# Hybrid encoder trunk: the convolution branch issued one step earlier, norm chains ahead of it, boundary columns of the gate scan, last down-projection pieces block by block, and layer 1's forward log difference moved to VectorE

**Trace summary.** One profiled execution on the slowest core, in us unless ns is written; L12 is line 12 of the kernel. 1 busy time (PEld: TensorE's weight loads), 2 busy tenths in 40 slices (PEclk: granted clock), 3 DMA queues, 4 the chain that ended last, 5 costly groups with the idle time before them and its releaser, 6 DMA issues.

```text
span 2003.7 us, 30243 instructions; the slowest of 8 cores (1999.2 to 2003.7 us)
## 1 busy us (share of the span) xinstructions
PE 1764.9 (88%) x10556; PEld 838.8 (42%) x10556; DVE 862.2 (43%) x1504; ACT 805.4 (40%) x1430; POOL 449.1 (22%) x588
## 2 busy tenths in 40 slices
PE   4676898898999999999988677778899999999996
PEld 1232444364444444444433234435444444444442
DVE  2345899466621211421144578844854121132213
ACT  3355787456411112111145588845842111131111
POOL 1011587420000000000022379964000000000000
PEclk9788898899999999999999889979999999999998
DMA  9342011147033356443645201110821443465343
GB/s 195 80 76 44 1 23 22 31 100 176 1 63 66 69 120 123 76 83 68 124 84 98 44 1 23 22 31 21 171 85 26 80 78 58 86 123 114 66 73 98
DMA packets 52660, 146.49 MB, mean 73 GB/s; under 512 B 5024, under 2 KB 15520, under 8 KB 50464
## 3 DMA queue, kind: packets, MB, share of 16 engines
q0 software_dynamic: 26000, 89.29, 26.7%
q1 hardware_dynamic: 26512, 55.26, 9.6%
HBM read 214.91 MB, written 18.91 MB: 117 GB/s over the span
## 4 chain that ended last, share of the span: by engine, by line
PE 71%; DVE 8%; issue 7%; ACT 7%; POOL 4%; DMA 2%; DVEq 0%; ACTq 0%; SPq 0%; POOLq 0%
PE ps L717 39%; PE ps L1166 15%; PE ps L1112 5%; ACT SCR L1187 4%; PE ps L751 3%; DVE hT L1545 2%; ACT mixT L1187 2%; PE ps L1085 2%; POOL SCR L517 1%; DVE SCR L1542 1%; PE ps L1089 1%; PE ps L1064 1%; PE ps L1046 1%; DVE SCR L1545 1%; DVE mixT L1545 1%
## 5 line engine op out<-in xcount | busy, mean ns | idle before, releaser
L717 PE MATMUL ps<-hT,WB 128*128 128x512 bf16 x4352 | 990.7, 387 | 62.5 <-DVE hT L1545 22.6
L717 PEld LDWEIGHTS ps<-hT,WB 128*128 128x128 bf16 x4352 | 424.1, 99 | 584.8 <-issue 114.7
L1187 ACT ACTIVATE SCR<-ps 128x512 f32<-128x512 f32 (+1 forms) x504 | 293.9, 593 | 615.3 <-PE ps L717 551.7
L1542 DVE TENSOR_TENSOR SCR<-SCR,ps 128x512 bf16<-128x512 f32 x176 | 121.1, 688 | 461.2 <-ACT SCR L1187 461.2
L1166 PE MATMUL ps<-SCR,WB 128*128 128x512 bf16 x1408 | 313.0, 379 | 0.0
L1187 ACT ACTIVATE SCR<-XT 128x512 bf16<-128x512 f32 x144 | 89.5, 630 | 356.9 <-DVE XT L1542 353.1
L1187 ACT ACTIVATE SCR<-SCR 128x512 f32<-128x512 f32 (+2 forms) x344 | 214.7, 644 | 31.9 <-POOL SCR L562 8.6
L1542 DVE TENSOR_TENSOR XT<-XT,ps 128x512 f32<-128x512 f32 x128 | 88.0, 688 | 316.6 <-PE ps L1166 268.1
L1166 PEld LDWEIGHTS ps<-SCR,WB 128*128 128x128 bf16 x1408 | 137.8, 98 | 166.1
L539 POOL DMA_DIRECT2D WB<-w_gu x44 | 31.5, 718 | 716.5 <-PE ps L717 520.1
L1112 PE MATMUL ps<-mixT,SCR 128*128 128x512 bf16 x512 | 120.3, 379 | 0.0
(11 more groups left out here) (115 smaller groups left out, 1577.6 us busy)
## 6 DMA issues: line engine op xcount, KB each, us to landing
WB<-w_gu POOLq DMA_DIRECT2D x44, 1024.0 KB, 9.3
WB<-w_dn POOLq DMA_DIRECT2D x32, 704.0 KB, 7.3
WB<-w_in POOLq DMA_DIRECT2D x14, 1024.0 KB, 10.5
mixT<-glu SPq DMA_DIRECT2D x32, 270.0 KB, 5.6
XT<-x SPq DMA_DIRECT2D x8, 1024.0 KB, 13.2
x_mid<-XT SPq DMA_DIRECT2D x32, 256.0 KB, 4.0
XT<-x_mid SPq DMA_DIRECT2D x8, 1024.0 KB, 12.3
out<-XT SPq DMA_DIRECT2D x32, 256.0 KB, 4.5
```

Of the source, the lines that this page charges most:

```text
L717: last = eng.matmul(bank[0:n, :], w[:, kc, c0:c0 + n], hT[:, kc, tb(blk)], start=kc == 0, stop=kc == KC - 1)
L1187: return eng.activation(out=out, in_=in_, func=func, **kw)
L1542: return eng.tensor_tensor(out=out, in0=a, in1=b, op=op)
```

**Starting point.**

| what | value |
|---|---|
| median of 3 runs | 2005.4 us (2005.19 to 2068.91) |
| the profiled execution itself | 2005.29 us, its slowest core's span 2003.7 us |
| the eight cores' spans | 1999.2 to 2003.7 us, mean granted clock 0.959 to 0.962 |
| TensorE matmul busy | 1764.9 us, 88% |
| VectorE, ScalarE, GpSimd busy | 862.2 us (43%), 805.4 us (40%), 449.1 us (22%) |
| GpSimd's 128x512 subtractions with BA/BBf and ENA/ENB as f32 or their bf16 product, 1180 to 1300 us | 18 take 24.2 us, mean 1343 ns |
| VectorE's 128x512 product inside XT, 1200 to 1300 us | 7 take 10.9 us, mean 1561 ns |
| two zero fills of Kbd inside step 16 of layer 0 (GpSimd, lines 631 and 633) | 3.53 and 3.51 us |
| bounds of the steps with a full recurrence, from the views | about 190 to 340 us (layer 0), 1140 to 1300 us (layer 1) |

**Task.**

```python
for l in range(2):
    h = rmsnorm(x, mix_norm_g[l])
    hq, hff, hfb, hi, hg, nq, nk, nv, ca, cg = split(h @ w_in[l])
    y_hg = hgrn2(hq, hff, hfb, hi, hg, lbs[l])     # forward + backward gated recurrence, chunks of 32
    y_na = neighbourhood_attention(nq, nk, nv, na_rpb[l])
    y_cv = conformer_conv(ca, cg, ...)             # GLU, depthwise conv of 31, LayerNorm, swish
    x = x + concat([y_hg, y_na, y_cv]) @ w_out[l]
    h = rmsnorm(x, ffn_norm_g[l])
    gt, up = split(h @ w_gate_up[l])
    x = x + (silu(gt) * up) @ w_down[l]
return rmsnorm(x, final_norm_g)

# in hgrn2, for each direction (forward is A, backward is B in the kernel):
f = lb + (1 - lb) * sigmoid(z);  k = (1 - lb) * sigmoid(-z)
b = cumsum(log f) in each chunk; q_in = q * exp(b); k_in = k * exp(-b)
# the kernel forms log f as ln(1 + lb*e^-z) - ln(1 + e^-z); lb is 0 in layer 0,
# so only layer 1 has the first term and a difference
```

**Change tried.**

- The convolution's projections, GLU, taps and LayerNorm of block b are issued one step earlier; the normalisation of the next input block (layer 0) stands ahead of them on ScalarE, VectorE and TensorE. The LayerNorm's sigmoid has a buffer for each half instead of one.
- The scan's input has a boundary column for each 128 tokens. It held 0, and half of the sum of logs was added as a bias in both exponentials that follow the scan. Now GpSimd's small operation writes -1/8 of each sum into that column ahead of the scan (the operation writes four columns), and the exponentials have no bias; the scan waits for it. The logs cover 512 columns instead of 516.
- In layer 1 the forward subtraction of the two logs runs on VectorE, just ahead of its scan; the backward one stays on GpSimd.
- The zero fills of Kbd move from step 16 to after the steps, ahead of those of Vbd; the scores of attention wait for K, the first use of Vbd for V.
- In the second half of the down projection the last four pieces (two output chunks x two blocks) run block by block instead of alternating, and the next norm of block 2 is started ahead of the last piece: five of its eight scalings stand before the last residual addition on VectorE.

```diff
+        DN = [[(fc, d2) for fc in range(KC) for d2 in range(2)] for half in range(2)]
+        DN[1][12:] = [(fc, d2) for d2 in range(2) for fc in (KC - 2, KC - 1)]
...
     def gate_difference(l, d, n, B, EN):                     # GpSimd
-        if l and 0 <= n < 16:
+        if l and d == "B" and 0 <= n < 16:
...
-    def middle(l, d, n):
+    def middle(l, d, n, B):
...
-        if l:
-            tt(src, src, sm(s + 2 + n % 2), ALU.subtract).then_inc(*h_pool.by((l, "d" + d, n)))
-            pool.wait_ge(h_pool, (l, "d" + d, n))
-        eng.tensor_scalar(out=mk_ap(small, c + n % 2, [[2, 2]]), in0=sm(56, 2), scalar1=src, scalar2=None,
-                          op0=ALU.mult).then_inc(*h_pool.by((l, "r" + d, n)))
+        src = mk_ap(small, s + n % 2, [[0, 4]])
+        out = c4(B[n % 2], 0 if d == "A" else 128, 129)
+        if l:
+            eng.tensor_scalar(out=out, in0=src, scalar1=sm(s + 2 + n % 2), scalar2=-0.125, op0=ALU.subtract,
+                              op1=ALU.mult).then_inc(*h_pool.by((l, "r" + d, n)))
+        else:
+            eng.tensor_scalar(out=out, in0=src, scalar1=-0.125, scalar2=None,
+                              op0=ALU.mult).then_inc(*h_pool.by((l, "r" + d, n)))
...
     def scan(l, d, n, B, C):                                 # VectorE
-        dve.wait_ge(*((h_pool, (l, "b" + d, n)) if l else (h_act, (l, "ln" + d, n))))
+        if l and d == "A":
+            dve.wait_ge(h_act, (l, "lnA", n))
+            b = t4(B[n % 2], 1, 128)
+            tt(b, b, t4(ENA, 1, 128), ALU.subtract).then_inc(*h_dve.by((l, "bA", n)))
+            dve.wait_ge(h_dve, (l, "bA", n))
+        elif l:
+            dve.wait_ge(h_pool, (l, "bB", n))
+        dve.wait_ge(h_pool, (l, "r" + d, n))
...
     def step(l, i):                                          # GpSimd
-        if i == 16:
-            pool.wait_ge(h_pe, (l, "o1", 11))
-            eng.memset(Kbd[0:64, :, :, 64:128], 0.0).then_inc(*a_pool.by((l, "K0")))
-            pool.wait_ge(a_pool, (l, "K0"))
-            eng.memset(Kbd[64:128, :, :, 0:64], 0.0).then_inc(*a_pool.by((l, "K")))
-            pool.wait_ge(a_pool, (l, "K"))
...
     def ffn(l):                                              # VectorE, end of the down projection
         tt(xs, xs, PS[4 + m % 2][:], ALU.add).then_inc(*f_add.by((l, half, fc, d2)))
-    for b in (2, 3):
-        for kc in range(KC):
-            next_normed(l, b, kc)
+        if half and n == 14:
+            for kc in range(5):
+                next_normed(l, 2, kc)
+    for kc in range(5, KC):
+        next_normed(l, 2, kc)
+    for kc in range(KC):
+        next_normed(l, 3, kc)
...
     def step(l, i):                                          # TensorE
     if i == -2:
+        load_sum(l, 1)
         conv_proj(l, 0, 0)
         conv_proj(l, 0, 1)
-        load_sum(l, 1)
+        conv_proj(l, 1, 0)
+        conv_proj(l, 1, 1)
     elif i == -1:
-        conv_proj(l, 1, 1)
         for t in range(4):
             values(l, 0, t)
+            if t == 1:
+                load_sum(l, 2)
+        conv_proj(l, 2, 0)
+        conv_proj(l, 2, 1)
```

More of the change, by code:

```diff
@@ L240, in build_once @@
         var = mixF[:, 4832:5344]
-        csg = mixF[:, 5344:5856]
+        csg = [mixF[:, 5344:5856], SCRF[:, 3608:4120]]
         nrst = [mixF[:, 6656:7168], mixF[:, 7680:8192]]
@@ L354, in nsum @@
                 return [("nsum", b)] if l == 0 else []
[L356 to L362, removed]
+            found = nsum(0) + nsum(1) + conv(0, 0) + conv(0, 1) + conv(1, 0) + conv(1, 1)
+            found += [("v", 0, 0), ("v", 0, 1)] + nsum(2) + [("v", 0, 2), ("v", 0, 3)] + conv(2, 0) + conv(2, 1)
+            found += tap(0) + [("v", 1, 0), ("v", 1, 1)] + nsum(3) + [("mean", 0), ("v", 1, 2), ("sqs", 0), ("v", 1, 3)]
+            found += conv(3, 0) + conv(3, 1)
+            found += tap(1) + [("v", 2, 0), ("v", 2, 1), ("mean", 1), ("v", 2, 2), ("sqs", 1), ("v", 2, 3)]
+            found += tap(2) + [("v", 3, 0), ("v", 3, 1), ("mean", 2), ("v", 3, 2), ("sqs", 2), ("v", 3, 3)]
+            found += tap(3) + [("mean", 3), ("sqs", 3)]
             return found
@@ L542, in gate_difference @@
             def gate_difference(l, d, n, B, EN):
-                if l and 0 <= n < 16:
+                if l and d == "B" and 0 <= n < 16:
                     pool.wait_ge(h_act, (l, "ln" + d, n))
-                    tt(B[n % 2], B[n % 2], EN, ALU.subtract).then_inc(*h_pool.by((l, "b" + d, n)))
-            def middle(l, d, n):
+                    o = 1 if d == "A" else 0
+                    tt(t4(B[n % 2], o, 128), t4(B[n % 2], o, 128), t4(EN, o, 128), ALU.subtract).then_inc(*h_pool.by((l, "b" + d, n)))
+            def middle(l, d, n, B):
                 if not 0 <= n < 16:
                     return
-                c, s = (16, 48) if d == "A" else (20, 52)
-                src = sm(s + n % 2)
+                s = 48 if d == "A" else 52
                 pool.wait_ge(h_act, (l, "ln" + d, n))
[L555 to L558, removed]
+                src = mk_ap(small, s + n % 2, [[0, 4]])
+                out = c4(B[n % 2], 0 if d == "A" else 128, 129)
                 if l:
-                    tt(src, src, sm(s + 2 + n % 2), ALU.subtract).then_inc(*h_pool.by((l, "d" + d, n)))
-                    pool.wait_ge(h_pool, (l, "d" + d, n))
-                eng.tensor_scalar(out=mk_ap(small, c + n % 2, [[2, 2]]), in0=sm(56, 2), scalar1=src, scalar2=None,
-                                  op0=ALU.mult).then_inc(*h_pool.by((l, "r" + d, n)))
+                    eng.tensor_scalar(out=out, in0=src, scalar1=sm(s + 2 + n % 2), scalar2=-0.125, op0=ALU.subtract,
[3 more added lines that the diff above has]
+                                      op0=ALU.mult).then_inc(*h_pool.by((l, "r" + d, n)))
             def keys_forward(l, n):
@@ L638, in step @@
                 queries_backward(l, i - 3)
-                gate_difference(l, "A", i + 2, BA, ENA)
                 scaled_forward(l, i, 1)
                 scaled_forward(l, i, 2)
-                middle(l, "A", i + 2)
+                middle(l, "A", i + 2, BA)
                 scaled_forward(l, i, 3)
@@ L648, in step @@
                 scaled_backward(l, i - 3, 2)
-                middle(l, "B", i - 2)
+                middle(l, "B", i - 2, BBf)
             eng.memset(zpad, 0.0).then_inc(*misc.by("zpad"))
@@ L668, in pool_program @@
                     pool.wait_ge(kb_in, "in")
[L669 to L672, removed]
                 tt(dg, mk_ap(kb[:, B_CID:B_CID + 32], 0, [[0, 8], [0, 8], [1, 32]]),
@@ L679, in pool_program @@
                             pool.wait_ge(x_h, (2, KC - 1))
-                        for k in range(2):
-                            last = eng.memset(c4(BBf[k], 128, 129), 0.0)
-                        last.then_inc(*misc.by((l, "BB")))
                         fetch(("h", l, 1))
@@ L693, in pool_program @@
                 pool.wait_ge(h_dve, (l, "gB", 15))
[L694 to L697, removed]
+                pool.wait_ge(h_pool, (l, "xB", 15, 0))
+                for name, buf in (("K", Kbd), ("V", Vbd)):
+                    eng.memset(buf[0:64, :, :, 64:128], 0.0).then_inc(*a_pool.by((l, name + "0")))
+                    pool.wait_ge(a_pool, (l, name + "0"))
+                    eng.memset(buf[64:128, :, :, 0:64], 0.0).then_inc(*a_pool.by((l, name)))
+                    pool.wait_ge(a_pool, (l, name))
                 pool.wait_ge(h_pe, (l, "o", 15))
@@ L960, in step @@
                 gate_forward(l, i + 2)
[L961 to L970, removed]
+                if 0 <= i <= 2:
+                    taps(l, i)
+                if i == 3:
+                    conv_mean(l, 3)
                 output(l, i - 4)
@@ L973, in step @@
                 if i == 3:
-                    conv_sqs(l, 2)
+                    conv_sqs(l, 3)
                 if i >= 16:
@@ L981, in step @@
                 if i == -2:
+                    load_sum(l, 1)
                     conv_proj(l, 0, 0)
                     conv_proj(l, 0, 1)
-                    load_sum(l, 1)
+                    conv_proj(l, 1, 0)
+                    conv_proj(l, 1, 1)
                 elif i == -1:
-                    conv_proj(l, 1, 1)
                     for t in range(4):
                         values(l, 0, t)
-                    load_sum(l, 2)
-                elif i == 0:
+                        if t == 1:
+                            load_sum(l, 2)
+                    conv_proj(l, 2, 0)
                     conv_proj(l, 2, 1)
[L992 to L997, removed]
+                elif 0 <= i <= 2:
                     values(l, i + 1, 0)
                     values(l, i + 1, 1)
-                    conv_mean(l, i - 1)
+                    if i == 0:
+                        load_sum(l, 3)
+                    conv_mean(l, i)
                     values(l, i + 1, 2)
-                    conv_sqs(l, i - 1)
+                    conv_sqs(l, i)
                     values(l, i + 1, 3)
```

(145 more changed lines are left out.)

3 lines of the change are left out of this document (removed).

**Outcome.** Faster: a run takes 3.2% less time than it did.

The changed kernel takes 1940.1 us (median), against 2005.9 us; the ratio is 0.9677, with a 95% interval of 0.9655 to 0.9700: 3.2% faster, about 65 us. The profiled executions have spans of 2003.7 and 1936.3 us.

A forecast was written before the change was run, and what follows sets the result against it. TensorE's work was taken as unchanged, so time could come only from stretches where it waits; 12 + 5 + 4 + 5 + 5 = 31 us less gave 1974 us, with a range of 1955 to 1992 us.

The forecast's parts named there:

- the earlier convolution: Convolution issued earlier in both layers: the same work moves between steps VectorE and ScalarE already fill badly; 5 us less altogether.
- Zero fills: Kbd's fills, 3.5 us each in GpSimd's step 16, moved behind the steps to run beside attention's value projections: 12 us less.
- The end and the layer boundary: Eight of sixteen final scalings before the last norm, 5 us less; VectorE freed sooner for layer 1's GLU, 4 us less.
- Subtraction on VectorE: Layer 1's steps: about 1.3 us leaves GpSimd per step, 0.7 to 1.5 us returns on VectorE; 5 us less over ten.
- The feared other side: Scan waits for GpSimd's boundary column, VectorE limits layer 1: 1.5 us in some 30 steps, 45 us back, near 2019 us.
- the prediction's other four terms: Gains apart from the convolution: 12 us for fills, 5 at the end, 4 at the layer boundary, 5 in layer 1's steps.

**Why the prediction was wrong.**

The forecast was 1974 us with a range of 1955 to 1992 us, most likely within 2%; the kernel takes 1940.1 us, 3.2% less than before. The direction was right, the size half.

**The main cause, and the term that failed.** The prediction gave the earlier convolution 5 us for both layers, on the ground that it "moves the same work between steps that VectorE and ScalarE already fill badly". With the convolution's new order alone in the old kernel, the time fell from 2005.9 to 1959.2 us, 47 us; with that order alone taken back from the new kernel it rose to 1976.4 us, 36 us. That is some 28 us ahead of the first output of the recurrence in layer 0 and some 15 us in layer 1's first steps. TensorE has the same matmuls there, and what limits the stretch isn't how much any engine has to do: it is a chain. VectorE in step 3 of layer 0 before the change (start us, us, operation, idle before it and its releaser):

```profile
186.01 0.69 DVE L1548 TENSOR_SCALAR mixT<-ps 128x512 f32<-128x512 f32 x1 [1.89 <-PE ps L769]
...
197.02 0.75 DVE L1545 SCALAR_TENSOR_TENSOR mixT<-SCR,cols_sb,mixT 128x512 bf16<-128x512 f32 x1 [0.55 <-ACT mixT L1187]
200.14 0.75 DVE L1545 SCALAR_TENSOR_TENSOR mixT<-SCR,cols_sb,mixT 128x512 bf16<-128x512 f32 x1 [2.37 <-ACT mixT L1187]
201.78 0.69 DVE L1577 CAST SCR<-SCR 128x1024 bf16<-128x1024 f32 x1 [0.89 <-ACT SCR L1187]
```

Block 2's LayerNorm starts here at 186.0 us and ends at 200.9 us; mean, deviation, the convolution's output and the sigmoid have one buffer each, so block 3's output is copied only at 201.8 us. TensorE, in its own order, has the sum of block 3 next: it waits from 192.5 to 202.6 us, 10.1 us, and then 3.5 us for block 3's variance to be read from the bank that the recurrence's scores take over.

```profile
202.62 1.01 PE L769 MATMUL ps<-SCR,kb_sb 128*128 128x512 bf16 x2 [10.08 <-DVE SCR L1577]
```

After the change step 3 holds one block's chain: VectorE's copy stands at 169.5 us and TensorE waits 4.7 us. In layer 1 the same wait falls from 10.9 to 4.7 us.

```profile
169.53 0.69 DVE L1564 CAST SCR<-SCR 128x1024 bf16<-128x1024 f32 x1 [0.89 <-ACT SCR L1171]
...
170.37 1.01 PE L758 MATMUL ps<-SCR,kb_sb 128*128 128x512 bf16 x2 [4.66 <-DVE SCR L1564]
```

With only taps and LayerNorm put back in their old steps the first output came 19.7 us later in layer 0 and 18.6 us later in layer 1, for a time of 1973.3 us (one execution). That is the main cause. The projections and input norms ahead add 9 us in layer 0, where the wait of 7.7 us for the values' last copy is gone and those for normalised blocks fall from 21.8 to 15.0 us; in layer 1 they give nothing. What the spreading owes to the order and what to the sigmoid's second buffer was not run apart. The trace speaks for the order: for want of that buffer ScalarE stands still 0.95 us in block 2's chain (the second half's sigmoid at 197.9 us waits for the first half's product), little against the 10.1 us.

VectorE and ScalarE are badly filled there, as the prediction says (in 20 to 224 us VectorE is busy for 95 of 204 us), but it took this for "little to gain". The number to read was TensorE's waits in the stretch, 62.7 us in 20 to 208 us, with the question which of them the new order fills.

**The clock came on top.** Before the change, behind the waits of 10.1 and 3.5 us, eight matmuls took 3.59 us and, 7 us later, eight took 1.89 us:

```profile
208.77 3.59 PE L717 MATMUL ps<-hT,WB 128*128 128x512 bf16 x8
...
216.22 1.89 PE L717 MATMUL ps<-hT,WB 128*128 128x512 bf16 x8 [0.78 <-ACT SCR L1187]
```

The granted clock of the first is 0.50, the 1.2 GHz level, and of the second 1.00, the 2.4 GHz level. Over layer 0's first stretches it rose from 0.83 and 0.85 to 0.90 and 0.94 with the change, and 5.6 of the 28.4 us are the same matmuls running faster. The Trainium skill, "TensorE: Matmul & The Clock Gate", Part 1, states that the throttled state is the default "and activity releases the throttle". The trace agrees: the stretch with less idle time has the higher granted clock.

**Zero fills: right, slightly small.** Two fills of 3.5 us each on GpSimd held the scaled states in step 16. Forecast 12 us for moving them behind the steps; with the fills put back the kernel takes 1955.1 us, 14 to 15 us more.

**The end and the layer boundary: a wait was overlooked.** The forecast had eight of sixteen final scalings done before the last norm, 5 us at the end and 4 us at the layer boundary. The eight do stand before the last norm, but that norm comes later itself. TensorE issues the sum of squares of a piece two pieces late, so that block 2's norm waits for a matmul behind the very last piece; the norm (3.2 us) and five scalings (3.4 us) then stand before the last residual addition, which starts 6.6 us late, and TensorE waits 7.6 us for its square. The last eight scalings start 10.6 us behind the last down piece, where all sixteen started 4.4 us behind it before. The end is 2 us shorter, the boundary has nearly as much waiting as without the reordering (10.0 against 10.8 us), and with the reordering taken back the kernel takes 1936.8 us against 1940.1 us: worth nothing that can be measured.

**Subtraction on VectorE: wrong place.** Forecast 5 us, because GpSimd was the fullest engine in layer 1's steps. With the subtraction back on GpSimd the kernel takes 1937.2 us against 1940.1 us, no difference that could be told, and the ten steps are even shorter, 122.3 against 125.7 us. So what brings these steps below 129.0 us isn't the move, and with the convolution's new order alone in the old kernel they take 129.2 us, so it isn't the order either. What remains of the change for them are the boundary columns: one small GpSimd operation instead of two, exponentials without bias. GpSimd does 115.2 of 120 us at 12.23 us a step there and did 115.7 of 120 us at 12.90 us a step: 11.7 us of work a step instead of 12.4. The two small operations took 11.0 us in the 120 us before, the one takes 5.7 us. The columns weren't run alone, so their 6.7 us (129.0 - 122.3) are inferred. In layer 0 ten steps take 110.3 us before and 110.0 us after, nothing, as forecast.

**The feared other side didn't come.** The scan's new wait for the boundary column shows as 3.2 us in 120 us of layer 1's steps (eight waits, the longest 0.7 us), not 1.5 us a step.

**The rest of the sum came out near by luck.** With the convolution's order put back and all else kept, the kernel takes 1976.4 us, 29.5 us less than before; the prediction's other four terms add up to 26 us. But 14 of these 26 us stood for the end, the boundary and the subtraction, and with either the reordering or the move taken back no loss can be measured. The fills give 14 to 15 us, the boundary columns, which the prediction counted as a risk only, an inferred 6.7 us; where the remaining 8 to 9 us come from is open. It is also open why the parts don't add up: 47 us for the order alone and 29.5 us for all else are 11 us more than both give together (65.8 us by the medians).

**What to carry to other kernels.**

A stretch where every engine is half idle is not a stretch without gain: look for chains whose stages share single buffers, and count how many of them stand in a row before the in-order matmul engine may go on. Spreading them, one a step, cost no work and gave 19 us a layer here, with a second buffer for one of the stages. And before an operation is called early, look up what feeds it: a norm placed before the last piece is as late as the sum of squares behind it.

**What was not expected of the hardware.**

- Moving a 128x512 f32 subtraction from an engine that is 96% busy (GpSimd, 1.3 us for one) to one that needs 0.68 us for it (VectorE) made ten steps 3.4 us longer. VectorE was 94% busy in the steps without it and 93% with it, GpSimd fell to 87%, and GpSimd then waited 12.2 us for ScalarE in 120 us.
- Two fills of 64x4096 bf16 take 3.5 us each on GpSimd, and in the in-order steps they cost TensorE some 7 us a layer (26 us from the 12th to the 13th output sum with them, 19 us without).
